# Block one's layer norms: centring and squares under the last projection, variance as sums per token

## What was changed

For the four norms behind projections, the mean of the first seven blocks (896 features) is made while the last unit runs, and taken from all eight blocks (`center_seven`) before that unit's result is added to the eighth. Squares of the seven are then made at once. The eighth alone now has a sum, so the rest of the mean is that sum over 1024: TensorE makes it once per token on partitions (`sum_made`) and once broadcast (`delta_made`), and the variance is the mean of squares less its square. The squares are summed with the squares as weights and a column of ones as the moving operand: four columns, one for each group of 128 tokens. In the mixer's norm, two blocks of squares are summed behind the last unit, and the others after the eighth block's sum; in the feed-forward's norm seven are summed within the last unit, between its third and fourth weight slot. Root and reciprocal work on those four columns; VectorE scales the identity by them into a 128x512 `diag`, and one matmul of ones with it broadcasts the result. The first two units of the following projection read each block in turn (`proj_pair`) and ScalarE applies gain and bias of all eight. The squares have a place of their own in the arena. The input's norm keeps its order.

```diff
         rl = Region()
-        rl.at = max(rm.at, r0.at)
+        rl.at = max(rm.at, r0.at, rf.at)
         sqr = rl.take(KD, S)
         lnm = rl.take(2, S)
+        diag = lnm[:, 0, :]
+        lns = rl.take(16)
...
-        step("ln_rstd")
         step("ln_scaled", 8)
-        step("ln_out_a", 6)
-        step("ln_out_v", 2)
+        step("ln_out", 8)
+        step("delta_made")
+        step("sum_made")
+        step("ln_shift")
+        step("ln_var")
+        step("ln_diag")
+        step("rstd_made")
...
-            def proj(tiles, name, ws, src, norm=None):
+            def proj(tiles, name, ws, src, norm=None, mean=None):
                 w, i = slot(ws)
                 o = tiles.open(name)
                 for k in range(KD):
@@ -2238,8 +2244,24 @@
                     m = pe.matmul(o, w[:, k, :], src[:, k, 0:S], start=k == 0, stop=k == KD - 1)
                     if k == 0:
                         first(m)
+                    if k == 1 and mean is not None:
+                        mean_of_seven(mean)
                 tiles.close(m)
                 free(i)
+
+            def proj_pair(tiles, names, ws, src, norm):
+                (w0, i0), (w1, i1) = slot(ws), slot(ws)
+                o = tiles.open_all(names)
+                for k in range(KD):
+                    pe.wait_ge(*normed(norm, k))
+                    m = pe.matmul(o[0], w0[:, k, :], src[:, k, 0:S], start=k == 0, stop=k == KD - 1)
+                    if k == 0:
+                        first(m)
+                    if k == KD - 1:
+                        m.then_inc(w_free[i0], 1)
+                    m = pe.matmul(o[1], w1[:, k, :], src[:, k, 0:S], start=k == 0, stop=k == KD - 1)
+                tiles.close_two(m)
+                free(i1)
...
-            def mean_of(it, bank):
+            def mean_of_seven(it):
 
                 pe.wait_ge(*at("ln_summed", it - 1))
-                pe.matmul(ps[:, bank, :], ones, acc, start=True, stop=False)
+                pe.matmul(ps[:, BA[0], :], ones, acc, start=True, stop=True).then_inc(STEPS["mean_made"][0], 1)
+
+            def token_sums(bank, src, first_, last):
+                for t in range(4):
+                    m = pe.matmul(ps[:, bank, t:t + 1], src[:, t * P:(t + 1) * P], ones[:, 0:1], start=first_ and t == 0,
+                                  stop=last and t == 3, skip_group_check=True)
+                return m
+
+            def squares_of(it, js):
+
+                for j in js:
+                    pe.wait_ge(*at("ln_sq", it, j))
+                    token_sums(BA[1], sqr[:, j, :], j == 0, False)
+
+            def norm_rest(it, js):
+
                 pe.wait_ge(*at("ln_ready", it, KD - 1))
-                pe.matmul(ps[:, bank, :], ones, xT[:, KD - 1, 0:S], start=False, stop=True).then_inc(STEPS["mean_made"][0], 1)
+                token_sums(BA[0], xT[:, KD - 1, 0:S], True, True).then_inc(STEPS["sum_made"][0], 1)
+                pe.matmul(ps[:, BA[2], :], ones, xT[:, KD - 1, 0:S], start=True, stop=True).then_inc(STEPS["delta_made"][0], 1)
+                squares_of(it, js)
+                pe.wait_ge(*at("ln_sq", it, KD - 1))
+                token_sums(BA[1], sqr[:, KD - 1, :], False, True).then_inc(STEPS["var_made"][0], 1)
+                pe.wait_ge(*at("ln_diag", it - 1))
+                pe.matmul(ps[:, BV[3], :], ones, diag, start=True, stop=True).then_inc(STEPS["rstd_made"][0], 1)
...
-                for i in range(3):
-                    proj(a, f"low{i}", ws, xT, 2 * L if i == 0 else None)
+                proj_pair(a, ["low0", "low1"], ws, xT, 2 * L)
+                proj(a, "low2", ws, xT)
...
+                pe.wait_ge(a_taken, a_up(L) + len(BA))
                 for i in range(2):
                     v = Maker(pe, outV, v_out(L, i), v_made, v_taken)
                     ws = Slots(w_out_(L, i))
                     for j in range(4):
                         pe.wait_ge(*at("merged", L, 7))
-                        proj(v, f"out{j}", ws, merged)
+                        proj(v, f"out{j}", ws, merged, mean=L * 2 + 1 if 4 * i + j == KD - 1 else None)
                     v.end()
                     flush()
-                pe.wait_ge(a_taken, a_up(L) + len(BA))
-                mean_of(L * 2 + 1, BA[0])
-                var_parts(L * 2 + 1, BA[1])
+                squares_of(L * 2 + 1, range(2))
+                norm_rest(L * 2 + 1, range(2, KD - 1))
                 a = Maker(pe, upA, a_up(L), a_made, a_taken)
                 for i in range(8):
                     ws = Slots(w_up_(L, i))
                     for j in range(4):
-                        proj(a, f"up{i}{j}", ws, xT, L * 2 + 1 if i == j == 0 else None)
+                        if i == j == 0:
+                            proj_pair(a, ["up00", "up01"], ws, xT, L * 2 + 1)
+                        if i or j > 1:
+                            proj(a, f"up{i}{j}", ws, xT)
                 a.end()
                 flush()
+                pe.wait_ge(a_taken, a_up(L) + (upA.n + len(BA)))
                 for i in range(2):
                     v = Maker(pe, dwnV, v_dwn(L, i), v_made, v_taken)
                     ws = Slots(w_dwn(L, i))
@@ -2376,11 +2423,13 @@
                             if s == 3:
                                 v.close(m)
                             free(si)
+                            if 4 * i + j == KD - 1 and s == 0:
+                                mean_of_seven(L * 2 + 2)
+                            if 4 * i + j == KD - 1 and s == 2:
+                                squares_of(L * 2 + 2, range(KD - 1))
                     v.end()
                     flush()
-                pe.wait_ge(a_taken, a_up(L) + (upA.n + len(BA)))
-                mean_of(L * 2 + 2, BA[0])
-                var_parts(L * 2 + 2, BA[1])
+                norm_rest(L * 2 + 2, ())
...
             def layer_norm(it, g0, b0, banks, to_h=False):
                 act.activation(lam[:, 9:10], ones[:, 0:1], ACT.Sqrt)
                 for j in range(KD):
-                    act.wait_ge(*at("ln_center", it, j))
+                    if it == 0 or j < KD - 1:
+                        act.wait_ge(*at("ln_center", it, j if it == 0 else j + 1))
+                    if it and j == KD - 1:
+                        act.wait_ge(*at("ln_ready", it, j))
                     act.activation(sqr[:, j, :], xT[:, j, 0:S], ACT.Square).then_inc(STEPS["ln_sq"][0], 1)
-                act.wait_ge(*at("var_made", it))
-                act.activation(lnm[:, 1, :], ps[:, banks[1], :], ACT.Sqrt, scale=1.0 / D, bias=lam[:, 8:9]).then_inc(STEPS["ln_root"][0], 1)
+                if it:
+                    act.wait_ge(*at("sum_made", it - 1))
+                    act.activation(lns[:, 0:4], ps[:, BA[0], 0:4], ACT.Square, scale=1.0 / D).then_inc(STEPS["ln_shift"][0], 1)
+                    act.wait_ge(*at("ln_var", it - 1))
+                    act.activation(lns[:, 8:12], lns[:, 4:8], ACT.Sqrt, bias=lam[:, 8:9]).then_inc(STEPS["ln_root"][0], 1)
+                else:
+                    act.wait_ge(*at("var_made", it))
+                    act.activation(lnm[:, 1, :], ps[:, banks[1], :], ACT.Sqrt, scale=1.0 / D, bias=lam[:, 8:9])\
+                       .then_inc(STEPS["ln_root"][0], 1)
                 if to_h:
                     act.wait_ge(*at("meta_made", 0))
                     act.activation(hT[:, :, 0:META], ps[:, TM, 0:P].rearrange("p (j n) -> p j n", j=KD), ACT.Copy)\
@@ -2423,10 +2482,10 @@
                             act.drain()
                             act.activation(sq2[:, j - 1, :], hT[:, j - 1, :], ACT.Square).then_inc(STEPS["sq2"][0], 1)
                     return
-                for j in range(6):
+                for j in range(KD):
                     act.wait_ge(*at("ln_scaled", it, j))
                     act.activation(xT[:, j, 0:S], xT[:, j, 0:S], ACT.Identity, scale=g0[:, j:j + 1], bias=b0[:, j:j + 1])\
-                       .then_inc(STEPS["ln_out_a"][0], 1)
+                       .then_inc(STEPS["ln_out"][0], 1)
...
-            def layer_norm(it, g0, b0, banks, to_h=False):
+            def layer_norm(it, banks):
                 dve.wait_ge(*at("mean_made", it))
                 for j in range(KD):
                     dve.scalar_tensor_tensor(xT[:, j, 0:S], ps[:, banks[0], :], -1.0 / D, xT[:, j, 0:S], ALU.mult, ALU.add)\
@@ -2529,19 +2588,63 @@
                 dve.drain()
                 dve.wait_ge(*at("ln_root", it))
                 dve.reciprocal(lnm[:, 0, :], lnm[:, 1, :])
-                dve.drain().then_inc(STEPS["ln_rstd"][0], 1)
+                dve.drain()
                 for j in range(KD):
                     dve.tensor_tensor(xT[:, j, 0:S], xT[:, j, 0:S], lnm[:, 0, :], ALU.mult).then_inc(STEPS["ln_scaled"][0], 1)
-                if to_h:
-                    return
+
+            def center_seven(it):
+
+                last = xT[:, KD - 1, 0:S]
+                dve.tensor_scalar(last, last, ALPHA, None, ALU.mult)
                 dve.drain()
```

(76 more changed lines are left out.)

## The program it belongs to

```python
def layer_norm(x, g, b):
    xf = x.astype(jnp.float32)
    mu = jnp.mean(xf, axis=-1, keepdims=True)
    var = jnp.mean(jnp.square(xf - mu), axis=-1, keepdims=True)
    return ((xf - mu) * lax.rsqrt(var + LN_EPS) * g + b).astype(x.dtype)

def first_block(x, ...):
    alpha = (2.0 * DEPTH) ** 0.25
    x = layer_norm(x, ln0_g, ln0_b)
    for l in range(DEPTH):
        mix = hybrid_mixer(x, w_in[l], ...)
        x = layer_norm(alpha * x + mix, ln1_g[l], ln1_b[l])
        hid = jnp.square(jax.nn.relu(jnp.einsum('bsd,df->bsf', x, w_up[l])))
        x = layer_norm(alpha * x + jnp.einsum('bsf,fd->bsd', hid, w_down[l]), ln2_g[l], ln2_b[l])
    return x
```

## Where the time went without the edit

| | us |
|---|---|
| median of 3 runs | 4281.32 (4278.13 to 4281.4) |
| profiled execution | 4285.27, span 4283.4, mean granted TensorE clock 0.992 |
| TensorE (PE) busy | 4141.5, 97% of the span |
| VectorE (DVE) busy | 1414.3, 33% |
| ScalarE (ACT) busy | 868.6, 20% |

### One profiled run, no edit

One profiled execution on the slowest core, in us unless ns is written; L12 is line 12 of the kernel. 1 busy time (PEld: TensorE's weight loads), 2 busy tenths in 40 slices (PEclk: granted clock), 3 DMA queues, 4 the chain that ended last, 5 costly groups with the idle time before them and its releaser, 6 DMA issues.

```text
span 4283.4 us, 60619 instructions
## 1 busy us (share of the span) xinstructions
PE 4141.5 (97%) x25176; PEld 2695.0 (63%) x25176; DVE 1414.3 (33%) x3578; ACT 868.6 (20%) x2216; POOL 324.8 (8%) x274
## 2 busy tenths in 40 slices
PE   8999999999999999999999999899999999999999
PEld 4666664444444666674434444687887788788878
DVE  4666631121002666650121000432234431323342
ACT  4232320010001233320010000332322212223220
POOL 0122300000000023210000000000110000011000
PEclk9999999999999999999999999999999999999999
DMA  3011112212221111002222222111111121111111
GB/s 121 33 37 35 45 41 88 80 63 79 74 79 64 50 45 45 31 22 94 85 69 72 76 78 74 54 55 55 59 55 53 57 69 60 50 60 60 57 58 64
DMA packets 71487, 261.60 MB, mean 61 GB/s; under 512 B 7936, under 2 KB 8064, under 8 KB 70960
## 3 DMA queue, kind: packets, MB, share of 16 engines
q1 hardware_dynamic: 69312, 250.62, 16.8%
q10 hardware_dynamic: 1904, 7.11, 0.5%
HBM read 253.51 MB, written 4.19 MB: 60 GB/s over the span
## 4 chain that ended last, share of the span: by engine, by line
PE 94%; DVE 3%; issue 1%; ACT 1%; DVEq 1%; ACTq 0%; DMA 0%; SPq 0%
PE ps L2238 30%; PE ps L1422 26%; PE ps L2372 10%; PE ps L2337 4%; PE ps L1441 2%; PE ps L1525 2%; PE ps L815 2%; PE ps L1585 2%; PE ps L773 2%; PE ps L2249 1%; PE ps L1544 1%; PE ps L2259 1%; PE ps L805 1%; PE ps L2280 1%; PE ps L858 1%
## 5 line engine op out<-in xcount | busy, mean ns | idle before, releaser
L2238 PE MATMUL ps<-xT,ring 128*128 128x512 f32 x2656 | 1163.4, 598 | 23.6 <-ACT xT L2428 23.6
L2238 PEld LDWEIGHTS ps<-xT,ring 128*128 128x128 f32 x2656 | 505.8, 192 | 657.9 <-issue 653.8
L1422 PE MATMUL ps<-xT,ring 128*128 128x264 f32 (+2 forms) x3392 | 782.7, 386 | 0.0
L1422 PEld LDWEIGHTS ps<-xT,ring 128*128 128x128 f32 (+1 forms) x3392 | 633.7, 190 | 110.3 <-issue 10.8
L2372 PE MATMUL ps<-arena,ring 128*128 128x512 f32 x1024 | 440.4, 593 | 1.9 <-issue 1.9
L2372 PEld LDWEIGHTS ps<-arena,ring 128*128 128x128 f32 x1024 | 194.5, 190 | 247.9 <-issue 247.9
L1422 PE MATMUL ps<-arena,ring 128*128 128x264 f32 (+1 forms) x1408 | 321.8, 386 | 5.9 <-DVE arena L1902 3.6
L1422 PEld LDWEIGHTS ps<-arena,ring 128*128 128x128 f32 x1408 | 266.7, 191 | 50.9 <-DVE arena L1902 5.1
L1672 ACT ACTIVATE arena<-ps 128x264 f32<-128x264 f32 (+8 forms) x316 | 122.3, 388 | 619.2 <-PE ps L1422 544.0
L2625 DVE TENSOR_TENSOR arena<-arena 128x512 f32<-128x512 f32 x64 | 44.3, 692 | 394.6 <-ACT arena L2491 394.6
L2337 PE MATMUL ps<-yT,ring 128*128 128x512 f32 x384 | 167.6, 593 | 2.3 <-ACT yT L1039 2.3
(11 more groups left out here) (334 smaller groups left out, 4599.8 us busy)
## 6 DMA issues: line engine op xcount, KB each, us to landing
ring<-in_weights SPq DMA_DIRECT2D x467, 512.0 KB, 3.4
arena<-skew_dram ACTq DMA_DIRECT2D x8, 448.0 KB, 3.0
arena<-in_x SPq DMA_DIRECT2D x1, 2048.0 KB, 7.6
out_rows<-arena SPq DMA_DIRECT2D x8, 256.0 KB, 2.9
skew_dram<-arena ACTq DMA_DIRECT2D x4, 511.5 KB, 5.8
consts<-in_const SPq DMA_DIRECT2D x1, 1256.0 KB, 10.2
consts<-in_const ACTq DMA_DIRECT2D x1, 1252.0 KB, 5.5
consts<-in_const SPq DMA_DIRECT2D x1, 128.0 KB, 2.3
```

The costliest lines, as they stand in the source:

```text
L1422: mm = pe.matmul(o[0:m, 0:cols.stop - cols.start], ws[:, k, 0:m], src[:, k, cols], start=k == 0, stop=k == nk - 1)
L2238: m = pe.matmul(o, w[:, k, :], src[:, k, 0:S], start=k == 0, stop=k == KD - 1)
```

## Timing with the edit

Slower: a run takes 0.52% more time than it did.

The changed kernel takes 4302.61 us (median of 5 runs, 4299.43 to 4306.33) against 4281.32 us. The ratio is 1.0052, 95% interval 1.0041 to 1.0064: 21 us slower. Its profiled execution took 4304.89 us, with a span of 4303.1 us and a mean granted clock of 0.986 (before: 0.992).

A forecast was written before the change was run, and what follows sets the result against it. TensorE was taken to bound the kernel. Each of four norms would take some 19 to 20 us against 16.9; four times 2.2 gave +9 us, so 4290 us, range 4270 to 4298.

The forecast's parts named there:

- the clock that falls during the sums: One-column variance sums in the four norms: granted clock 0.50 as at the kernel's end, about 0.18 us per later instruction.
- The price of a norm: Each norm: mean and correction 1.7, sums 11.4, waits, tail, sometimes 2 of clock; some 19 to 20 us against 16.9.
- 72 sums: Per norm, 64 variance instructions plus 8 for correction: about 2 us for 20, 0.18 each for 52; 11.4 us against 7.1.
- the broadcasts: In each norm, two broadcasts beside the sums; the tail's broadcast matmul was put at 0.9 us.
- the 16 matmuls behind the 56: Under the feed-forward unit, matmuls behind the sums would start at half clock and lose about 2 us.
- the pair at the input: Pairs of projections behind norms: halve the pace that the scaling must hold and cost TensorE nothing.
- the tail and what went under the unit: Centring (4.87 us) and seven squares go under the last unit; finished variance to next projection takes 4.6 us against 5.9.
- The other side: Sums cut up by broadcasts and projections keep full clock: 72 take 7.2 us, norm about 14, kernel 4270; faster 0.19.

## Review

### Why the prediction was too low

The prediction was 4290 us, 9 us slower, with a range up to 4298; it came out 21 us slower. The direction was right, and so was the mechanism, the clock that falls during the sums. The price of a norm was too low, and one wait was put at nothing.

- **The main cause.** The change sums the squares with matmuls of one column, 64 instructions per norm and 8 more for the mean's correction by the eighth block, and during them the granted clock of TensorE falls from 1.00 to 0.50 (2.4 to 1.2 GHz) although the engine is busy without a gap: 10.20 of 10.20 us at 0.50 in the first mixer's norm. With 128 columns in each sum and nothing else changed, the clock stayed at 1.00 through the sums, the 48 of them behind the correction took 5.5 us in place of 10.2, and the kernel took 4278.0 us in place of 4302.6: all of the loss is gone. The Trainium skill, page "TensorE: Matmul & The Clock Gate", section "What's actually happening", says that the gate follows how busy the engine has been recently. The trace agrees for the idle tail before the change, 5.9 us, behind which the projection runs at 0.50; for the sums it shows half clock at a busy share of 100%, so the profile's busy share does not tell which way the clock goes.

- **Mis-sized: what a norm costs.** The forecast took 72 sums at 11.4 us and 19 to 20 us for the whole of a norm against 16.9. In the first mixer's norm the sums took 13.9 us (16 at full clock in 1.94, then 8 in 1.70 and 48 in 10.24, which is 0.21 us each at half clock). The forecast had 0.18, from 11 sums counted in 2.00 us of a stream of the same kind at the end of the kernel before. Such a count includes instructions that the stretch cuts at its edges. The whole group is this row of the kernel before:

```profile
4257.02 8.03 PE L1601 MATMUL ps<-consts,arena 128*128 128x1 f32 x48
```

Less the 2.00 us taken for the first 20, the other 28 took 0.215 us each, and with that price the forecast's 72 sums come to 13.2 us. The half clock was also not charged to the broadcasts: that of the correction took 2.06 us and that of the reciprocal 2.07, with 0.9 taken for each. The first mixer's sum is 0.9 of mean + 13.9 + 2.1 + 0.3 of wait + 5.6 of tail = 22.8 us. In the feed-forward part the sums were not priced too low (56 took 8.1 to 9.0 us, the 16 behind the unit 2.0), but the 16 matmuls behind the 56 lost 2.5 to 3.3 us, with 2 taken. The adding up fell short as well: the forecast's own terms make 18.2 to 19.6 us for a mixer's norm and 20.2 to 21.6 for a feed-forward's, on average 3.0 above 16.9 and not 2.2. In the traces the mixers' stretches grew by 6.1 and 3.9 us and the feed-forward's by 4.5 and 5.2: 19.7 in all in place of 9.

- **Missed: the pair at the input.** The forecast said that working two projections side by side costs TensorE nothing. Behind the norms inside the layers that held: the up projections take 222.4 and 221.5 us from first matmul to last, where the kernel before has 222.2 and 222.6. At the input it cost 5 us: opening two accumulators waits for a hand-over that ScalarE makes only behind its last output of the norm, so the first projection starts at 53.4 us in place of 48.5. With the pair undone there alone, it started at 47.7 us and the kernel took 4295.8 us.

- **Right: the tail and what went under the unit.** From finished variance to the next projection 4.6 us were forecast; with the 128-column sums it is 4.7 us (911.3 to 916.0), and 5.6 in the changed kernel, where the broadcast runs at half clock; before it was 5.9. With the sums of seven blocks left out the kernel took 4262.5 us, 18 below the kernel before: early centring, hidden squares and the small root do save time.

- **The other side, as it was told.** At full clock, the forecast said, the kernel would take 4270 us. With 128 columns in each sum, which kept the full clock there, it took 4278 us. Of the 8 us, 4 to 5 are the pair at the input. The norms gained less too: their stretches are 5.4 us shorter than before the change in all, where 14 us for a norm against 16.9 would make it 11 to 12. The clock also fell in the tail's waits, so that the first projections still began at 0.53.

Left open: both edits together (128-column sums and no pair at the input) were not tried. Code that the change leaves alone was 4.9 us shorter in the trace of the changed kernel, which hides the 4.9 us of the start in the total; the cause of most of it is not known, nor whether the half clock that this trace has at 570 to 580 us, in the first mixer, is in every run. How much of a stream of one-column sums runs before the clock falls varied from 16 sums in one norm to 24 in another and to all of 48 at the end of the kernel with 128-column sums in its norms, so a price for it can be off by some us either way.

### What to carry to other kernels

Price a stream of tiny matmuls with the granted clock that such a stream has in the profile, and charge that clock to everything behind it until the rows show 1.00 again. Take the price from a whole group, its time over its count, and not from the count in a short stretch. A wider matmul that keeps the clock can be cheaper than a narrow one that does the same with fewer columns: here 0.115 us against 0.21. When a kernel opens two accumulators at once, look up who hands over the second one, and behind what: a semaphore that counts in an engine's order can tie it to work that has nothing to do with it.

### What the hardware showed that was not expected

- Matmuls with 128x128 weights and one column took 0.11 us each at full clock (16 in 1.94 us) and 0.21 us at half (48 in 10.24), and the same with 128 columns 0.115 us (48 in 5.52): at full clock, 127 further columns cost next to nothing.
- In the first mixer's norm the half clock held from about 910.4 us, through sums, broadcasts and waits of 1.7 to 1.8 us, into the first projections at 929.70 to 935.20 (0.56), about 24 us of one norm. How much of that end is the sums' doing is not shown: before the change the projection behind the idle tail began at 0.50 too.
